# Norm sums over four column groups, with root and reciprocal on a quarter of the columns

## The edit

The sum over partitions is written to four groups of 32 partitions: group g takes a quarter of the tokens, with weights of ones that are 32 wide. The PSUM tile is then a quarter as wide. The root and the reciprocal work on that width. A second product brings the factors to all partitions and tokens: its weights are column 32g of the unit matrix repeated 128 times, which picks partition 32g of RST. Its tiles are ("rs", i), and the multiplications read them from PSUM instead of RST from SBUF. TensorE waits for the reciprocal inside the norm.

```diff
+            def spread(g):
+                return IDENT[:, 32 * g:32 * g + 1].to_broadcast([128, 128])
+            def group_sums(b, sq, n):
+                for k in range(KT):
+                    x = sq(k)
+                    for g in range(4):
+                        i = mm(b[32 * g:32 * g + 32, 0:n // 4], ONES[:, 0:32], x[:, n // 4 * g:n // 4 * (g + 1)],
+                               k == 0, k == KT - 1)
+                return i
             def norm_sum(i, sq, n):
-                sum_squares(("ss", i), sq, n, KT,
-                            lambda k: pe.wait_ge(sem("squares"), 4 * i + k // 2 + 1) if k % 2 == 0 else None)
+                b = claim(("ss", i))
...
+                done(group_sums(b, ready, n), ("ss", i))
+                wait_drained(pe, ("ss", i))
+                b = claim(("rs", i))
+                for g in range(4):
+                    ins = mm(b[:, n // 4 * g:n // 4 * (g + 1)], spread(g), RST[:, 0:n // 4], True, True)
+                done(ins, ("rs", i))
```

In `scaled` and `residual`:

```diff
-                rstd(("ss", i), RST[:, 0:w], D, w)
+                rstd(("ss", i), RST[:, 0:w // 4], D, w // 4)
+                wait_written(dve, ("rs", i))
+                rst = bank(("rs", i))[:, 0:w].unsqueeze(1).to_broadcast([128, 2, w])
```

Gated heads: the four sums go to the four groups of one tile, each 512 columns wide; one root and one reciprocal serve all four; four products of 512 columns spread them. The multiplication with gain and gate is moved to VectorE's copy out of PSUM, so that one multiplication a head stands behind the spreading. TensorE does the first four steps of three quarters of `out_a` ahead of the spreading:

```diff
+            for h in range(GLA_H):
+                i = mm(b[32 * h:32 * h + 32, :], ONES[:, 0:32], EX[:, h // 2, T * (h % 2):T * (h % 2) + T], True, True)
+            done(i, "ssg")
...
+            for m in range(3):
+                claim(("ya", m))
+            for kt in range(4):
+                wait_weight(pe, ("out_a", 0), kt)
+                wait_drained(pe, ("o", 2 * kt + 1))
+                for m in range(3):
+                    out_a(m, kt)
+            wait_drained(pe, "ssg")
+            for h in range(GLA_H):
+                b = claim(("rg", h))
+                done(mm(b, spread(h), RST[:], True, True), ("rg", h))
```

Differential heads: two tiles of four heads each instead of eight tiles, the first ahead of mod(23) and the second behind it; two roots and two reciprocals of 256 columns; eight products of 256 columns spread them:

```diff
+            head_sums(0)
             mod(23)
+            head_sums(1)
             for h in range(DIFF_H):
-                sum_squares(("ssd", h), lambda k: SQD[:, h, :], 256, 1,
-                            lambda k: pe.wait_ge(sem("diff_squares"), h + 1))
+                wait_drained(pe, ("ssd", h // 4))
+                b = claim(("rd", h))
+                done(mm(b[:, 0:256], spread(h % 4), RST[:, 256 * (h // 4):256 * (h // 4) + 256], True, True), ("rd", h))
```

More of the change, by code:

```diff
@@ L141, in plan @@
     mod(14)
-    tiles.extend(("ssg", h) for h in range(4))
+    tiles.append("ssg")
+    tiles.extend(("rg", h) for h in range(4))
     for n in range(2):
@@ L175, in plan @@
         tiles.append(x)
+    tiles.append(("ssd", 0))
     mod(23)
@@ L178, in plan @@
         linear(("out_c", n), "w_out_c", 0, KT, 512 * n, 512 * n + 512, ("yc", 4 * n + 3))
-    tiles.extend(("ssd", h) for h in range(8))
+    tiles.append(("ssd", 1))
+    tiles.extend(("rd", h) for h in range(8))
     tiles.extend(("yc", m) for m in range(8))
-    tiles.extend([("ss", 5), ("ss", 6)])
+    tiles.extend([("ss", 5), ("rs", 5), ("ss", 6), ("rs", 6)])
     tiles.extend([("lg", 0), ("lg", 1)])
@@ L840, in _, with out_a @@
             mod(14)
+            pe.wait_ge(sem("gla_squares"), GLA_H)
+            b = claim("ssg")
             for h in range(GLA_H):
[L842 to L850, removed]
-            quarters = [(128 * j, 128 * j + 128) for j in range(4)]
-            linears(("out_a", 0), [(("ya", m), quarters[m]) for m in range(4)], hx, T, y_ready)
+                i = mm(b[32 * h:32 * h + 32, :], ONES[:, 0:32], EX[:, h // 2, T * (h % 2):T * (h % 2) + T], True, True)
+            done(i, "ssg")
+            quarters = [(128 * j, 128 * j + 128) for j in range(4)]
+            def out_a(m, kt):
+                c0, c1 = quarters[m]
+                return mm(bank(("ya", m)), weight(("out_a", 0), kt)[:, c0:c1], hx(kt), kt == 0, kt == KT - 1)
+            for m in range(3):
[9 more added lines that the diff above has]
+                done(mm(b, spread(h), RST[:], True, True), ("rg", h))
+            claim(("ya", 3))
+            for kt in range(4):
+                out_a(3, kt)
+            for kt in range(4, KT):
+                wait_weight(pe, ("out_a", 0), kt)
+                wait_drained(pe, ("rg", kt - 4))
+                ins = [out_a(m, kt) for m in range(4)]
+            for m in range(4):
+                done(ins[m], ("ya", m))
             for m in range(4, 8):
@@ L1333, in _ @@
             mod(14)
-            for h in range(GLA_H):
-                root_of(("ssg", h), DV, T)
+            root_of("ssg", DV, T)
             for m in range(8):
@@ L1406, in _ @@
             attend(diff_steps())
+            root_of(("ssd", 0), 2 * DIFF_D, 256)
             mod(23)
-            for h in range(DIFF_H):
-                root_of(("ssd", h), 2 * DIFF_D, 256)
+            root_of(("ssd", 1), 2 * DIFF_D, 256)
             for m in range(8):
@@ L1506, in _ @@
             act.wait_ge(sem("moe_sum"), 1)
-            root(PS[:, 0, 0:256], D)
+            root(PS[:, 0, 0:64], D)
         @block.vector
@@ L1863, in _ @@
             attend(vector_steps(diff_steps()))
-            mod(22, 23)
+            for half in range(2):
+                rstd(("ssd", half), RST[:, 256 * half:256 * half + 256], 2 * DIFF_D, 256)
+            for h in range(DIFF_H):
+                wait_written(dve, ("rd", h))
+                drained_by(V_.scalar_tensor_tensor(H[:, h, T_CTX:T], OD[:, h, :], SMALL[:, 4:5],
+                                                   bank(("rd", h))[:, 0:256], ALU.mult, ALU.mult), ("rd", h))
+                if h == 3:
+                    mod(22, 23)
             coefs(1, 2, 3)
[L1866 to L1869, removed]
             after_drained([("yc", m) for m in range(8)])
```

90 lines of the change are left out of this document (58 added, 32 removed).

## What the kernel has to compute

```python
h = _rmsnorm(x, g_pre_mix[i]) * (1.0 + mod[1]) + mod[0]
...
x = x + mod[2] * _rmsnorm(y, g_post_mix[i])
...
h = _rmsnorm(x, g_pre_ffn[i]) * (1.0 + mod[4]) + mod[3]
...
x = x + mod[5] * _rmsnorm(f, g_post_ffn[i])
```

## Baseline

| | |
|---|---|
| median of three runs | 2482.84 us |
| profiled execution | 2474.47 us |
| its span, first to last instruction | 2472.6 us |
| TensorE busy | 2258.5 us, 91% |
| VectorE busy | 1417.0 us, 57% |
| ScalarE busy | 1095.2 us, 44% |
| mean granted TensorE clock | 0.946 |

### Profiler output for the unedited kernel

How to read it: one execution, slowest core, us unless ns; L and a number is a source line. 1 busy time by engine, 2 the same in 40 slices (tenths; PEclk the granted TensorE clock), 3 DMA queues, 4 the chain that set the end, 5 groups by cost and what they waited for, 6 DMA issues and landing times.

```text
span 2472.6 us, 25315 instructions
## 1 busy us (share of the span) xinstructions
PE 2258.5 (91%) x10600; PEld 1773.6 (72%) x10600; DVE 1417.0 (57%) x1316; ACT 1095.2 (44%) x1048; POOL 0.2 (0%) x4
## 2 busy tenths in 40 slices
PE   5998889799999979968699998999999999899997
PEld 2764675378887849736587877888878787788785
DVE  1415763342223253483598875656969787565596
ACT  1423311242222253052476764445757676354573
POOL 0000000000000000000000000000000000000000
PEclk9998878899999989988799999999999999999999
DMA  8121331323222233201197984665969798466593
GB/s 344 57 102 52 137 137 68 142 97 102 98 90 85 85 147 126 80 23 73 48 395 301 375 339 155 221 221 212 385 263 394 295 381 334 156 219 226 206 386 136
DMA packets 67034, 475.65 MB, mean 192 GB/s; under 512 B 7232, under 2 KB 8384, under 8 KB 9920
## 3 DMA queue, kind: packets, MB, share of 16 engines
q1 hardware_dynamic: 65840, 471.45, 50.1%
q10 hardware_dynamic: 1040, 2.10, 0.2%
HBM read 472.47 MB, written 1.05 MB: 192 GB/s over the span
## 4 chain that ended last, share of the span: by engine, by line
PE 83%; DVE 10%; ACT 3%; issue 2%; DMA 1%; DVEq 0%; SPq 0%; ACTq 0%
PE PS L573 80%; PE PS L837 2%; PE PS L977 1%; DMA X<-x_dram 1%; DVE RST L1549 1%; DVE W_LO L1878 1%; DVE AREA L1743 1%; DVE STAT L1661 1%; ACT W_HI L1146 1%; DVE AREA L1585 1%; ACT H L1187 1%; DVE X L1590 0%; DVE AREA L1670 0%; DVE AREA L1668 0%; PE PS L746 0%
## 5 line engine op out<-in xcount | busy, mean ns | idle before, releaser
L1878 DVE TENSOR_TENSOR W_LO<-RAW,W_HI 128x2048 fp32r<-128x2048 f32 x336 | 765.4, 2292 | 209.4 <-ACT W_HI L1146 203.5
L1146 ACT ACTIVATE W_HI<-RAW 128x2048 fp32r<-128x2048 f32 x336 | 639.0, 1914 | 238.3 <-PE PS L573 232.8
L573 PE MATMUL PS<-W_HI,XH 128*128 128x512 f32 x1120 | 446.7, 399 | 28.0 <-issue 19.2
L573 PE MATMUL PS<-W_LO,XH 128*128 128x512 f32 x1120 | 440.0, 393 | 1.6 <-issue 1.6
L573 PE MATMUL PS<-AREA_R 128*128 128x512 f32 (+2 forms) x960 | 351.1, 366 | 20.1 <-DVE H_R L1569 19.2
L573 PE MATMUL PS<-W_HI,XL 128*128 128x512 f32 x896 | 352.7, 394 | 0.0
L573 PE MATMUL PS<-H_R,AREA_R 128*128 128x512 f32 (+2 forms) x760 | 291.7, 384 | 0.0
L1576 DVE TENSOR_TENSOR W_LO<-RAW,AREA_R 128x2048 fp32r<-128x2048 f32 (+2 forms) x54 | 121.1, 2248 | 256.3 <-ACT AREA_R L1204 256.2
L573 PEld LDWEIGHTS PS<-W_HI,XH 128*128 128x128 f32 x1120 | 212.5, 190 | 76.0 <-issue 22.0
L573 PE MATMUL PS<-AREA 64*128 64x128 f32 (+6 forms) x1264 | 216.7, 372 | 32.3 <-issue 12.4
L573 PEld LDWEIGHTS PS<-W_LO,XH 128*128 128x128 f32 x1120 | 212.6, 190 | 42.7
(11 more groups left out here) (198 smaller groups left out, 2123.8 us busy)
## 6 DMA issues: line engine op xcount, KB each, us to landing
RAW<-stream_dram SPq DMA_DIRECT2D x444, 1024.0 KB, 5.1
X<-x_dram ACTq DMA_DIRECT2D x1, 2048.0 KB, 29.4
CONST<-const_dram SPq DMA_DIRECT2D x1, 1633.0 KB, 12.6
RAW<-stream_dram SPq DMA_DIRECT2D x2, 768.0 KB, 9.2
out_dram<-X SPq DMA_DIRECT2D x1, 1024.0 KB, 4.5
PARAM<-param_dram SPq DMA_DIRECT2D x1, 882.5 KB, 4.6
RAW<-stream_dram SPq DMA_DIRECT2D x1, 512.0 KB, 3.8
RAW<-stream_dram SPq DMA_DIRECT2D x1, 128.0 KB, 2.2
```

The costliest lines, as they stand in the source:

```text
L573: return nc.tensor.matmul(out, lhsT, rhs, start=start, stop=stop)
L1146: nc.scalar.activation(high_part(g, 0, PIECE), slot(n_pre + g), ACT.Copy).then_inc(sem("hi_made"), 1)
L1878: V_.tensor_tensor(low_part(g, 0, PIECE), slot(n_pre + g), high_part(g, 0, PIECE).bitcast(f32), ALU.subtract).then_inc(sem("lo_made"), 1)
```

## Forecast, written ahead of the run

TensorE, busy 91% of the span, was taken as the bound, with norms breaking its stretches; 6.6 + 10.9 + 9.3 - 1.0 + 2.3 + 4.3 = 32.4 us off 2482.84 gave about 2450.5, own range 2444 to 2460.

## Measured

The edit saved 1.6% of the run time.

The changed kernel takes 2443.92 us, median of four runs (2440.34 to 2445.07), beside 2480.45 (2477.96 to 2483.38) for the kernel before on the same chip: a ratio of 0.984, 95% interval 0.983 to 0.986, and 36.5 us between the medians. The forecast was 2450.5 us from a gain of 32.4; the measured time lies 0.08 us under the lower end of its own range (2444 to 2460). In two later comparisons the unaltered kernel gained 37.3 and 38.0.

What follows compares the result with a forecast made beforehand.

Steps and rivals of the forecast that it cites:

- the sum of the places: All norms and heads: the gains and losses place by place add up to 32.4 us gained.
- the gated heads: Four sums of 512 columns get cheaper, but four unit products add 3.68 us: 1.0 us lost.
- the fourth and the sixth norm: Fourth: residual starts 4.5 us earlier; sixth, first of the last three norms: 1.8 us gained.
- the differential heads: Output product starts earlier after two head sums and eight unit products: 2.3 us gained.
- the last norm: Last of the three 256-token norms: 1.5 us gained, its 64-column sums charged like 128 columns.
- Root and reciprocal: In 512-token norms, on 128 columns: root 0.34 us, reciprocal 0.96 us; 2.72 us of chain saved per norm.
- The price of a sum: 64 short products per norm sum, 62 or 32 ns each: 4.0 us at low clock, 2.1 at high.
- unit product: Product between reciprocal and multiply that spreads the factors: 1.1 us at fast clock or 1.9 at low, bounds 0.6 and 3.0.
- the total is 28: Last three norms: by the overhead rule their 64-column sums gain nothing, total 28 instead of 32.
- cold-norms rival: Norms and stretches behind: clock stays at 0.50, only 18.7 us gained, 2464 us; chance 0.17.
- What is last: Third and fifth norm: VectorE's weight split, not the sums, is the last thing before the reciprocal; 4.8 us gained each.
- the 4.9 case: Differential heads: with unit products at the fast clock, 4.9 us gained instead of 2.3.

Runs made afterwards that it cites:

- best_busy: best plus dummy TensorE products ahead of the third and fifth norm's sums: 2433.53 us, ratio 0.980.
- empty work: Changed kernel plus dummy TensorE products in the idle stretch ahead of the third and fifth norm's sums: 2443.35 us, ratio 0.984.
- best: Changed kernel, gated heads as before, ScalarE's copies and split earlier, exponent moved, root table loaded early, VectorE's modulation between differential-head reciprocals: 2434.17 us, ratio 0.981.

## Review

### Why the prediction came out as it did

**The mechanism** was right where it was worked out: the sum of the places is 31.6 us against 32.4. That it came so close is in part luck: the gated heads, the fourth and the sixth norm gave 0.7 to 0.9 us less each than their terms, the differential heads and the last norm 1.1 and 1.2 more. Root and reciprocal cost 0.34 and 0.96 us as estimated; the multiply reads its factor from PSUM at no cost (4.99 us against 5.00).

**The price of a sum.** Forecast 62 and 32 ns a product for 128 columns, from the earlier trace rows; measured 57 and 30. For 64 columns I charged as much as for 128. That step failed: they cost 30 ns at the slow pace (64 in 1.94 us at a granted clock of 0.50) and 17 at the fast one, where the kernel best_busy has

```profile
2411.52 1.10 PE L575 MATMUL PS<-AREA,CONST 128*32 128x64 f32 x64 [3.11 <-DVE AREA L2082]
```

So the last norm gained 2.7 where 1.5 stood. The sixth and seventh could not use the cheaper sums: those wait for ScalarE's squares (1.90 us at 1143.68, see below), and with the slow unit product they gained 1.0 and 0.9 where 1.8 and 1.0 stood. The Trainium skill (TensorEngine Tiling (Array Packing), Instruction Overhead) puts the overhead of a product at some 60 cycles, the time of 60 columns. The prediction read this as a rule by which sums of 64 columns gain nothing and the total is 28; but 64 columns already lie above that floor. Here halving 128 columns nearly halved the price. The 62 ns of the Trainium skill (TensorE: Matmul & The Clock Gate, Back-to-back issue gap) appear in no sum on four groups at the fast pace; the 89 ns on one group are near the 81 ns which that section has for 128 columns in a stream of loads and products.

**The unit product.** Bounds 1.1 and 1.9 us, measured 1.16 and 2.08. In the fourth norm I took the fast price and got the slow one: 0.7 of the 4.5 us missed. What I overlooked is that the exponent and its table load, which I had on ScalarE's way, leave TensorE idle for 4.09 us. The cold-norms rival was thus partly true: seven of the eight unit products ran at the slow price in the first profile (six in each of the two others). But the long stretches behind the first, third and fifth norm changed by -2.7, +0.2 and +1.7 us, where it charged 5.1 in all.

**What is last.** VectorE's split stands ahead of the third reciprocal as forecast; one link deeper stand ScalarE's copies behind the squares, worth 5.2 us, and the prediction stopped short of them.

**Gated heads.** +1.0 was right as a count (+1.1 in the one pairing at an equal, fast start); the first profile showed +1.9. That the rest is clock is likely, but not shown.

**Differential heads.** Two errors of opposite sign: the clock was fast for the first products (the 4.9 case), and a wait of 1.16 us for VectorE's modulation, which stands between its fourth and fifth head, was not seen. The wait for the second reciprocal, which the forecast feared would take the gain to 0, was 0.51 us. Counted from the end of the attention's products, as the forecast counts, the gain is 4.1 us.

**Not in the forecast:** out_c is 1.8 us shorter: TensorE had idled 4.33 us ahead of it before, and does not now, and the granted clock over it is 0.97 instead of 0.92. The experts take 6.6 more.

**The base.** I subtracted the gain from the median of three runs of before, 2482.84 us, 2.4 above the 2480.45 of the comparison; that is 2.4 of the 6.6 us by which the forecast is too high. The other 4.1 are gain between medians (36.5) that the sum (32.4) does not have. The traces differ by 29.4 us only, since the profiled execution of before is a fast one: 2 of 34 other executions of before are shorter, and the medians lie 6 to 10 us above it. The three profiled executions of the changed kernel (2445.1, 2451.1 and 2448.2) lie 1 to 5 us above its medians (2443.9 to 2446.4). In which stretches an execution of before at its median loses those 6 to 10 us stays open, as it was not profiled. The spread of the first mixer's stretch in one kernel (327.6 to 333.1) shows that single stretches can move so much.

### What to carry to other kernels

When a sum over partitions writes the same result to all 128 partitions, 32 are enough: put it on four column groups with neighbours on different groups. It is the overlap that pays, and root and reciprocal shrink with the width. Price each short product twice, at either clock, by what TensorE did before it, and look one link behind the engine that will be last. A gain of a few us per place must be read in the place: between three profiled executions of one kernel a single stretch moved by up to 5.5 us.

### What was not expected of the hardware

The clock falls within a norm: behind the same wait of 2.24 us the third norm's unit product took 2.07 us in the first profile of after and 1.16 in the third; behind 3.93 and 4.09 us of idling it was slow wherever it was looked at, and the sums behind empty work were fast.

In two places the granted clock reads 1.00 although the sums take as long as at the slow pace: the first norm's (3.64 us) and those of the norm at 1143.68 (1.90). Table by stretches of after, columns as above; the first place in the second profile of this kernel; and ScalarE's squares of after at the second place:

```profile
46.00:49.60 3.60, 3.60 (x65) 1.00 1.01 416
1143.70:1145.50 1.80, 1.62 (x64) 1.00 0.89 332
```

```profile
46.10:49.30 3.20, 3.20 (x61) 0.50 1.02 417
```

```profile
1142.91 2.19 ACT L1237 ACTIVATE AREA<-AREA 128x512 f32<-128x512 f32 x4
```

Both have a plain reason. The first profile holds no record of the clock ahead of 57.26 us, and where there is none the column reads 1.00; the second has records from 11.77 us on, and there the same sums have 0.50. At 1143.68 the clock was fast and the sums waited for the squares: they start in four bursts of 16, the last three 0.52 us apart, and TensorE is busy for 1.62 of 1.80 us.

The experts' loop, which no edit was meant to touch, takes another time in each of three programs, and the same in the three profiles of the changed one: from the first expert's 48 products to the last sums 1211.3 us before, 1219.5, 1219.6 and 1219.3 after, 1217.1 in best. The granted clock over it is 0.99 before and 0.98 after. The chain shows where: an idle stretch between experts that is put down to issue, and the 24 products behind it, once at the fast pace and once not. Chain in order of time (start, us, what) of before, then of after:

```profile
1350.32 3.08 issue
1353.40 5.72 PE PS L573 x24
```

```profile
1315.51 3.33 issue
1318.84 7.36 PE PS L576 x24
```

Ahead of the last sums after has one such gap more, 2.13 us on VectorE (the row at 2424.72). In best it is gone. What in the program sets these gaps was not tried.
